# One program for the attention stage and the second output stage: operands loaded and split in the last head, the first products placed between the last turns

### Which function is being tuned?

```python
def mla_mixer(...):                      # layer 1, need_ctx is False
    ...
    o_lat = jnp.moveaxis(o_blk, 0, 1).reshape(bsz, n_lat, MLA_DIM)      # 16 heads of 128: 2048 columns
    y_lat = (o_lat * jax.nn.silu(s_lat[3])) @ w_out                     # [1024, 2048] @ [2048, 1024]
...
h_lat = layer_norm(DEEPNORM_ALPHA * h_lat + g_l * y_lat, ln_g[layer], ln_b[layer])
```

### What does the change do?

`stage_out` for layer 1 no longer opens a program of its own: `stage_attend` creates its tiles in the space that attention frees piece by piece, its PSUM banks are the score banks and three banks of the ring, and it goes on in the same program with no barrier. Weight blocks 0 to 7 and the first-half `m` pieces of tiles 0 and 1 are loaded in heads 14 and 15 and split at the ends of tiles (14, 7), (15, 0), (15, 1) and (15, 5): one, one, four and four pieces. The products of weight blocks 0 and 1 stand ahead of the last turns and ahead of the last `PV`. The second-half `m` pieces are loaded after the last `PV`.

```diff
-        if layer == 1:
-            s = Space(nc, ctx, "o1")
...
-            out = Output(nc, a, s, 1, places, ...)
-        if layer == 1:
-            block = ctx.enter_context(nc.Block())
...
-            REST = [("m", 0, 0), ("w", 0), ("m", 1, 0)] + weights(1, 6) + [("m", 0, 1), ("m", 1, 1)] + weights(6, KM)
+            REST = weights(8, 13) + [("m", 0, 1), ("m", 1, 1)] + weights(13, KM)
...
@@ -1289,17 +1279,10 @@
                 for k in range(6, 8):
                     out.load_w(sp, k)
                 sp.wait_ge(*tail["mix"])
-            else:
-                load_m(0, 0)
-                out.load_w(sp, 0)
-                load_m(1, 0)
-                for k in range(1, 6):
+                load_m(0, 1)
+                load_m(1, 1)
+                for k in range(8, KM):
                     out.load_w(sp, k)
-            load_m(0, 1)
-            load_m(1, 1)
-            for k in range(6 if layer else 8, KM):
-                out.load_w(sp, k)
-            if layer == 0:
                 sp.dma_start(ln_col[:, :, :], a["ln_col"]).then_inc(col_in, 16)
             load_res(0)
             load_res(1)
@@ -1338,7 +1321,13 @@
             if layer == 0:
                 pool.wait_ge(*tail["mix"])
                 pool.wait_ge(*tail["gates"])
+            else:
+                pool.wait_ge(*tail["queries_split"])
             pool.dma_start(g_bc[:, :], a["g_rows"][layer, variant(0):variant(0) + 1, :].partition_broadcast(P)).then_inc(g_in, 16)
+            if layer == 1:
+                pool.wait_ge(*tail["values_done"])
+                for stored in tail["stored"]:
+                    pool.wait_ge(*stored)
             pool.dma_start(ln_g[:, :], a["ln_g"][layer:layer + 1, :].partition_broadcast(P)).then_inc(rows_in, 16)
             pool.dma_start(ln_b[:, :], a["ln_b"][layer:layer + 1, :].partition_broadcast(P)).then_inc(rows_in, 16)
             pool.memset(eps[:, :], LN_EPS).then_inc(eps_ok, 1)
@@ -1472,6 +1461,9 @@
             def first_pair():
 
                 for k in range(KM):
+                    if layer == 1:
+                        for op in tail["ring_ops"].get(k, ()):
+                            tail["ring_op"](op)
                     pe.wait_ge(w_ok, k + 1)
                     for n in range(2):
                         if k % H == 0:
@@ -1486,6 +1478,8 @@
             def project(n, between=()):
                 if n >= YB:
                     pe.wait_ge(y_read, half_at[(n - YB, 1)])
+                elif layer == 1:
+                    pe.wait_ge(*tail["third_banks"])
                 for o in range(2):
                     if o:
                         for m in between:
@@ -1510,6 +1504,9 @@
             if layer == 0:
                 pe.wait_ge(*tail["projected"])
                 pe.wait_ge(*tail["y_bank"])
+            else:
+                pe.wait_ge(*tail["scores_read"])
+                pe.wait_ge(*tail["ring_read"])
             first_pair()
             if layer == 0:
                 pe.wait_ge(*tail["turned"])
@@ -1591,7 +1588,7 @@
         keep["rope"] = sb("rope", [P, 2, LAT], kv_lo + 8 * T)
         x = kv_lo + 8 * T + 8 * LAT + 512
         self.eps, self.q_gain, self.kv_gain = sb("eps", [P, 1], x), sb("q_gain", [P, 3], x + 32), sb("kv_gain", [P, 2], x + 64)
-        keep["t_at"] = {"u": keep["u_at"], "w": at["w"][2], "lat": at["lat"], "small": x - 512}
+        keep["t_at"] = {"u": keep["u_at"], "w": at["w"][2], "lat": at["lat"], "lq": at["lq"], "lkv": at["lkv"], "small": x - 512}
         self.u_in = {(j, k): s.sem(f"u_in{j}{k}") for j in range(2) for k in range(KD)}
         self.w_in = [s.sem(f"w_in{b}") for b in range(L_SLOTS)]
         self.set_ok, self.free_a, self.free_d = s.sem("set_ok"), s.sem("free_a"), s.sem("free_d")
@@ -1947,6 +1944,18 @@
         wq_src = a["od_w_uq"].rearrange("a (k p) n -> p (a k) n", p=P)
         wk_src = a["od_w_ukv"].rearrange("a (k p) n -> p (a k) n", p=P)
         zg_src, og_dst = a["zgT"], a["ogT"]
+        ROW, lq_at, lkv_at = 8 * D, keep["t_at"]["lq"], keep["t_at"]["lkv"]
+        v_at, prob_at, turn_at = u_at + 16 * T + 24 * LAT, u_at + 32 * T + 24 * LAT, u_at + 40 * T + 24 * LAT
+        places = {"w": [lkv_at, lkv_at + 16 * T, lkv_at + 16 * T + ROW, lat_at, lq_at, lq_at + ROW, lq_at + 2 * ROW, lat_at + ROW,
+                        u_at + 8 * T, u_at + 16 * T + 8 * LAT, u_at + 16 * T + 16 * LAT, lkv_at + 8 * T, prob_at, v_at, v_at + ROW, w_at],
+                  "m": [u_at, u_at + 16 * T, w_at + ROW, pt_at], "res0": pt_at + ROW, "res1": pt_at + ROW + 4 * D, "y0": pt_at + 2 * ROW,
+                  "y1": v_at + 2 * ROW, "g_bc": turn_at, "ln_g": w_at + 2 * ROW, "ln_b": w_at + 2 * ROW + 4 * D, "small": turn_at + 4 * LAT}
+        last, end = AH - 1, ("PV", AH - 1, 1)
+        old, third = ("T", last, QT - 2, 2), [("T", last, QT - 1, g) for g in range(2)]
+        y_banks = [[S[:, 0:512], S[:, 512:1024]], [S[:, 1024:1536], ring[at[old] % RING][:, :]], [ring[at[op] % RING][:, :] for op in third]]
+        out = Output(nc, a, Space(nc, ctx, "o1"), 1, places, y_banks, [])
+        OUT_SPLITS = {(last - 1, 7): [("w", 0)], (last, 0): [("w", 1)], (last, 1): [("w", 2), ("w", 3), ("w", 4), ("m", 0, 0)],
+                      (last, 5): [("w", 5), ("w", 6), ("w", 7), ("m", 1, 0)]}
         block = ctx.enter_context(nc.Block())
 
         bank = lambda op: ring[at[op] % RING]
@@ -1989,6 +1998,10 @@
             col = (op[2] % 4) * P
             return pt[half][:, c0:c0 + n, col:col + P], ps[:, 0:n * P].rearrange("p (c e) -> p c e", e=P)
 
+        tail = {"ring_ops": {1: TAIL[:3], 2: TAIL[3:]}, "scores_read": (exp_ok, tile(last, QT)), "ring_read": (ring_free, at[old]),
+                "third_banks": (ring_free, at[third[1]]), "values_done": (ring_done, at[end]),
+                "queries_split": (qs_ok, AH), "stored": [(og_out[x], 16 * AH) for x in range(2)]}
+
         @block.sync
         def _(sp):
             def weights(kind, h):
@@ -2020,9 +2033,31 @@
                     weights("k", nxt)
                 if nxt < AH and split_here(h, t) and split_here(h, t) != ("q", nxt + 1):
                     weights(*LOADS[load_no[split_here(h, t)]])
-            store(AH - 1, 1)
-            for x in range(2):
-                sp.wait_ge(og_out[x], 16 * AH)
+                if (h, t) == (last - 1, 5):
+                    sp.wait_ge(ring_done, max(at[("v", last // 2, 4)], at[("kn", last, 1)]))
+                    sp.wait_ge(turn_ok, 2 * PAIRS)
+                    for k in range(4):
+                        out.load_w(sp, k)
+                if (h, t) == (last, 0):
+                    sp.wait_ge(ring_done, at[("qn", last, 1)])
+                    for k in range(4, 8):
+                        out.load_w(sp, k)
+                    sp.wait_ge(qk_done, tile(last, 0))
+                    out.load_m(sp, 0, 0)
+                    out.load_m(sp, 1, 0)
+            sp.wait_ge(qk_done, tile(last, QT))
+            for k in range(8, 12):
+                out.load_w(sp, k)
+            sp.wait_ge(ring_done, at[("T", last, QT - 1, 2)])
+            out.load_w(sp, 12)
+            store(last, 1)
+            sp.wait_ge(ring_done, at[end])
+            sp.wait_ge(og_out[0], 16 * AH)
+            out.load_m(sp, 0, 1)
+            out.load_m(sp, 1, 1)
+            for k in range(13, KM):
+                out.load_w(sp, k)
+            sp.wait_ge(og_out[1], 16 * AH)
 
         @block.gpsimd
         def _(pool):
@@ -2122,6 +2157,8 @@
                     high(op)
                 if split_here(h, t):
                     split(*split_here(h, t))
+                for piece in OUT_SPLITS.get((h, t), ()):
+                    out.high(act, *piece)
             for op in TAIL:
                 high(op)
 
@@ -2210,6 +2247,8 @@
                     low(op)
                 if split_here(h, t):
                     split(*split_here(h, t))
+                for piece in OUT_SPLITS.get((h, t), ()):
+                    out.low(dve, *piece)
             for op in TAIL:
                 low(op)
 
@@ -2300,8 +2339,9 @@
                 scores(h, t)
                 for op in values(h, t) + turned_ops(moved(h, t)) + projections(h, t):
                     ring_op(op)
-            for op in TAIL:
-                ring_op(op)
+            tail["ring_op"] = ring_op
+
+        stage_out(nc, a, keep, 1, out, block, tail=tail)
 
 
 def numbered(events):
@@ -2382,7 +2422,6 @@
             stage_modulate(nc, a, keep)
             stage_even(nc, a, keep)
         stage_attend(nc, a, keep)
-        stage_out(nc, a, keep, 1)
 
 
 # ---- launch: one core ----
```

### What did one profiled run look like?

One profiled execution on the slowest core, in us unless ns is written; L12 is line 12 of the kernel. 1 busy time (PEld: TensorE's weight loads), 2 busy tenths in 40 slices (PEclk: granted clock), 3 DMA queues, 4 the chain that ended last, 5 costly groups with the idle time before them and its releaser, 6 DMA issues. The chain is left out here.

```text
span 2988.5 us, 38357 instructions
## 1 busy us (share of the span) xinstructions
PE 2880.1 (96%) x15527; PEld 2466.0 (83%) x15527; DVE 1538.7 (51%) x2793; ACT 1189.9 (40%) x1980; POOL 249.8 (8%) x290
## 2 busy tenths in 40 slices
PE   6999999999999999999999997999999999999798
PEld 4788888888888888888887876888888888887587
DVE  6636553655266525653354215656666656665444
ACT  5313322332233213332244214666666666665400
POOL 2100000000000000001220000202202112020000
PEclk9899999999999999999999998999999999999799
DMA  6311231113111311163351320100000100100522
GB/s 192 98 31 45 54 109 31 45 53 110 31 45 50 113 31 45 43 223 112 120 162 53 99 78 26 34 30 26 30 25 27 33 22 30 33 19 18 193 85 85
DMA packets 220177, 200.77 MB, mean 67 GB/s; under 512 B 12037, under 2 KB 190613, under 8 KB 220002
## 3 DMA queue, kind: packets, MB, share of 16 engines
q1 hardware_dynamic: 204946, 176.52, 19.4%
q0 software_dynamic: 4656, 16.56, 1.4%
q10 hardware_dynamic: 10400, 5.24, 0.6%
HBM read 157.34 MB, written 40.95 MB: 66 GB/s over the span
## 5 line engine op out<-in xcount | busy, mean ns | idle before, releaser
L40 PE MATMUL e_pj<-e_u_hi,e_w_hi 128*128 128x512 f32 (+1 forms) x864 | 309.9, 359 | 1.0 <-PEq L57 1.0
L40 PE MATMUL e_pj<-e_u_hi,v_w_hi 128*128 128x512 f32 (+1 forms) x864 | 309.4, 358 | 0.0
L41 PE MATMUL e_pj<-e_u_lo,e_w_hi 128*128 128x512 f32 (+1 forms) x864 | 307.7, 356 | 0.0
L42 PE MATMUL e_pj<-e_u_hi,e_w_lo 128*128 128x512 f32 (+1 forms) x864 | 307.4, 356 | 0.0
L41 PE MATMUL e_pj<-e_u_lo,v_w_hi 128*128 128x512 f32 (+1 forms) x864 | 307.3, 356 | 0.0
L42 PE MATMUL e_pj<-e_u_hi,v_w_lo 128*128 128x512 f32 (+1 forms) x864 | 306.9, 355 | 0.0
L2081 ACT CAST t_pt_hi<-t_ring 128x512 fp32r<-128x512 f32 (+1 forms) x384 | 181.4, 519 | 238.2 <-PE t_ring L2265 238.2
L2166 DVE TENSOR_TENSOR t_pt_lo<-t_ring,t_pt_hi 128x512 fp32r<-128x512 f32 (+1 forms) x384 | 216.2, 598 | 53.0 <-ACT t_pt_hi L2081 51.4
L2092 ACT ACTIVATE t_prob<-t_scores,t_bias 128x1280 f32<-128x1280 f32 x128 | 170.5, 1332 | 104.5 <-DVE t_bias L2182 103.7
L40 PEld LDWEIGHTS e_pj<-e_u_hi,v_w_hi 128*128 128x128 f32 x864 | 164.2, 190 | 23.9 <-issue 2.6
L42 PEld LDWEIGHTS e_pj<-e_u_hi,e_w_lo 128*128 128x128 f32 x864 | 164.8, 191 | 23.1
(11 more groups left out here) (451 smaller groups left out, 6660.1 us busy)
## 6 DMA issues: line engine op xcount, KB each, us to landing
e_w_raw<-in_ev_w_in SPq DMA_DIRECT2D x72, 512.0 KB, 4.7
v_mw<-in_mod_w SPq DMA_DIRECT2D x32, 512.0 KB, 3.8
l_w_raw<-in_od_w_in SPq DMA_DIRECT2D x21, 512.0 KB, 4.0
o_m_raw<-mixT SPq DMA_DIRECT2D x20, 512.0 KB, 5.4
o_w_raw<-in_ev_w_out SPq DMA_DIRECT2D x16, 512.0 KB, 9.4
zgT<-l_lat_q POOLq DMA_DIRECT2D x16, 512.0 KB, 3.5
t_zg<-zgT SPq DMA_DIRECT2D x32, 256.0 KB, 2.8
ogT<-t_zg SPq DMA_DIRECT2D x32, 256.0 KB, 2.0
```

Of the source, the lines that this page charges most:

```text
L40: nc.tensor.matmul(out, whi, xhi, start=first, stop=False)
L41: nc.tensor.matmul(out, whi, xlo, start=False, stop=False)
L42: return nc.tensor.matmul(out, wlo, xhi, start=False, stop=last)
```

### How long did it take before?

| what | value |
|---|---|
| median of three executions | 2988.89 us |
| profiled execution: own time, span of its trace | 2990.25 us, 2988.5 us |
| granted TensorE clock over the span | 0.984 |
| PE / DVE / ACT busy over the span | 96% / 51% / 40% |
| PE busy of 20 us, at 2740, 2760, 2780, 2800, 2820 us | 17.23, 13.82, 8.04, 16.67, 20.00 |
| granted clock in the same five | 1.00, 0.77, 0.67, 0.79, 1.00 |
| DVE busy of 20 us, the same five | 9.99, 9.49, 3.14, 15.20, 9.30 |
| step from one 512-column matmul to the next, in a filled stretch | 0.227 us |
| waits of PE after 2700 us: for `t_prob` of L2092 | 7.4 us in 5 waits, the longest 2.0 |

### What was expected?

TensorE was taken to set the end. At most 25 us gained, less 10 for delays at two four-split places, 5 for slow scores and 1 for single splits, gives 9 us gained: 2979 us, between 2966 and 2986 us.

### What happened to the run time?

| | before | after |
|---|---|---|
| median time, 9 executions of each | 2989.01 us | 2979.78 us |
| lowest and highest | 2987.99 and 2991.09 us | 2978.25 and 2985.76 us |
| profiled execution: own time, span | 2990.25, 2988.5 us | 2983.1, 2981.3 us |

What follows compares the result with a forecast made beforehand.

Steps and rivals of the forecast that it cites:

- The gain of 25 us at most, 19.6 of it behind the last PV: From the last scores to the last product: 19.6 us of TensorE idle or slow time goes, about 6 us more around the turns.
- the forecast's lost time: Between the last PV and the last product: 193.7 us for 768 matmuls that take 174.1 us, so 19.6 us lost.
- Blocks 0 and 1 fill the 3.44 us wait before the last turns: Around the last turns: products fill waits of 3.44 and 1.4 us, which with the slow PV make up about 6 us.
- No stall at blocks 8 to 15: After the last PV: the new loads come 6 blocks (16 us) later, their splitting fits, and no stall is expected.
- Each place with four splits delays the next scores by 5 us: Tiles (15, 1) and (15, 5): four low halves (4.9 us) ahead of the next maximum delay it and next scores 5 us.
- The clock falls behind such a wait, 3 us a place, 5 in the sum: Last head: TensorE waits over 6 us, then some 3 us of slow scores per place; counted as 5, one partly hidden.
- The single splits cost 1 us: Tiles (14, 7) and (15, 0): splitting a single piece at each costs 1 us.
- If the splits are absorbed under the PV, about 2967 us: Last head: a case where the splits are absorbed under the PV and the time is about 2967 us.
- the price: In the last head, the splits cost 10 us of delays, 5 us of slow scores and 1 us for single splits.
- The forecast net gain of 9 us: Whole kernel: 25 - 10 - 5 - 1 = 9 us gained.

### Why was the prediction right, and where its steps were off?

The prediction was 2979 us, 2966 to 2986, with 78% for a gain of over 0.2%; the time is 2979.78 us (ratio 0.9972 [0.9962, 0.9982]).

The main cause of the outcome: joining the two programs, with the operands ready and two blocks of products between the last turns, takes 25.2 us out of the stretch from the turns of tile (15, 6) to the last product, and the eight splits ahead of two maxima, with the two single ones, put 14.5 us back into the last head. With no split in the last head and no product between the turns, but the same loads, attention's last PV ended 14.3 us sooner and the kernel took 2977.14 us, less than the change. With the same splits written ahead of the turned halves, so that they run during the PV, it took 2973.95 us.

- **The gain of 25 us at most, 19.6 of it behind the last PV.** Right in size. From the end of the last PV to the end of the last product it took 193.73 us for 768 matmuls before, and takes 168.81 us for 744 now, 0.227 us each with no wait. Of these 24.9 us 5.4 are the 24 products that now stand ahead, and 19.5 are idle and slow time that is gone. (768 steps of 0.227 us are 174.3 us and not 174.1, so the forecast's lost time should have been 19.4 us.) Together with the stretch ahead of it that is 25.2 us.
- **Blocks 0 and 1 fill the 3.44 us wait before the last turns, the 1.4 us wait behind them and the time of the slow PV, about 6 us.** In the trace of before the three are 3.4, 1.4 and 2.7 us (the PV took 9.5 us for 30 products that take 6.8 at the full clock), so 7.5 us and not 6. The two blocks put 5.4 us of products there and the stretch grew no longer, so the forecast's gain of 25 us still comes out. But the first part of the mechanism was wrong. TensorE still waits 2.92 us before the last turns: block 0 stands behind a wait for the last exponential and for the low halves of the turned tile (15, 6), as it writes the score banks and one bank that held those turns. Those halves end at 2788.64 us and block 0 starts at 2788.75 us. The profile calls this wait "issue"; the times of VectorE name it. The normalisation that the last turns need ends only 0.5 us later, so block 0 fills 0.5 us of the 3.44. Against the kernel with both blocks moved behind the last PV, the rest of what they fill is the wait for the last turned halves (1.8 us) and time that the PV lost to the half clock (2.5 us). That kernel's PV ended at nearly the same moment and it took 2984.28 us, 4.5 us more. Not tried: nine of the twelve products of block 0 write score banks, which the exponential had read by 2787.1 us, but the wait for the turned halves stands ahead of all twelve; with the wait behind the nine they could start some 1.5 us sooner (an estimate from these times).
- **No stall at blocks 8 to 15.** Right: TensorE waits for nothing between 2803 us and the last product.
- **Each place with four splits delays the next scores by 5 us.** Right in mechanism, a little too large: the maximum came 4.5 us later and the scores 4.2 us, with waits of 5.5 us where over 6 were forecast. With one piece instead of four at tile (15, 5) the wait there was 2.1 us and the other stayed 5.5 us.
- **The clock falls behind such a wait, 3 us a place, 5 in the sum.** Right in mechanism, 2.3 us at each place, 4.6 together; nothing of it was hidden. The scores stepped by 0.43 us after 5.5 us of idle time. The Trainium skill, "TensorE: Matmul & The Clock Gate", section "Wait — 56ns, not 53.3ns?", gives a step of 426.7 ns for 512 columns at the low rate; the trace agrees. For the full rate it gives 215.7 ns; here the steps are 0.227 us, and the measurement decides.
- **The single splits cost 1 us.** 1.5 us: the wait before the scores of tile (15, 1) grew from 2.00 to 3.48 us, and was 2.01 us again with no split in the last head.
- **If the splits are absorbed under the PV, about 2967 us.** With the eight splits written there the kernel took 2973.95 us: the waits were still 3.0 us, where 1.34 us would be all of it absorbed, and the clock still fell behind some of them.

The terms were off by a few tenths to 1.6 us, the price too high by 1.5 us in all (16 against 14.5). The forecast net gain of 9 us is 10.7 us by the traces, up to the last product, and 9.2 us by the medians. 0.5 us of the difference lies behind the last product (10.5 us to the end of the span, before 10.0); the rest is inside the scatter of the executions. That the medians give 9.2 where 9 was forecast is in part luck. The changed kernel's nine times lie in two groups (below), and their median is the highest of the lower group, which has five; with one more of the nine in the upper group the gain would be about 6 us.

### What carries over to other kernels?

When work is moved into the idle time of an engine, ask which instruction stands behind it in that engine's order, and not how busy the engine is: VectorE was busy for 9 to 14 of every 20 us of the last head before the change, and four splits still cost 4.2 us, because the one instruction that TensorE was waiting for was written after them. Put such work where its engine waits for a long product; the same eight splits moved there gave back 5.8 us. And when a change joins several ideas, run it once without each. Here one program with the early loads, with no split and no product inside attention, took 2977.14 us where the kernel before took 2989.8: more than the gain of the whole change. The splits inside the last head cost more than they brought until they were moved.

### What did the runs show of the hardware that was not expected?

The same wait does not always end at the same clock. The scores of tile (15, 1) came after a wait of 3.48 us in three of these kernels; in the changed kernel all of them ran at the full clock, while with the turns ahead of the products, and with the splits under the PV, most of them ran at 0.43 us a step, though not from the first: the step grew some 1.2 us after the scores had begun. The granted clock of 2720 to 2740 us was 1.00 in the first and 0.91 in the other two. A wait of 2.92 us before weight block 0 was followed by full-clock products in the changed kernel; with one piece instead of four split at tile (15, 5) it was followed by 1.5 us of full-clock products and then by slow ones. Likewise a wait of 3.44 us before the last turns was followed by turns of 2.37 us in the kernel before and of 1.28 us in the one with the turns ahead of the products, where the PV after the next wait (1.77 us) was then slow. The Trainium skill says in "TensorE: Matmul & The Clock Gate", section "What's actually happening", that the number of slow matmuls of one kernel varies from run to run. Each kernel here has one trace, so no run shows this for one and the same kernel.

The changed kernel's nine times lie in two groups, five from 2978.25 to 2979.78 us and four from 2983.1 to 2985.76 us. The profiled execution (2983.1 us, mean clock 0.985) is of the upper group, and 3.0 us of it arose up to 1831 us, in code that the change leaves alone; the granted clock of 1580 to 1600 us was 0.93 there. The lower group's mean clock is 0.986 to 0.988, the upper's 0.985 to 0.986. That the clock makes the two groups is likely, but only one of the nine has a trace, so it stays argued and not shown.
